# Attention heads' 1 / rms moved from ScalarE to GpSimd, and their turned outputs taken three steps later

**Profiler page.** How to read it: one execution, slowest core, us unless ns; L and a number is a source line. 1 busy time by engine, 2 the same in 40 slices (tenths; PEclk the granted TensorE clock), 3 DMA queues, 4 the chain that set the end, 5 groups by cost and what they waited for, 6 DMA issues and landing times. The chain is left out here.

```text
span 2639.3 us, 48150 instructions; the slowest of 8 cores (2625.7 to 2639.3 us)
## 1 busy us (share of the span) xinstructions
PE 2373.8 (90%) x16914; PEld 1234.7 (47%) x17046; DVE 1119.2 (42%) x1595; ACT 1608.6 (61%) x2038; POOL 102.4 (4%) x124
## 2 busy tenths in 40 slices
PE   7988884888888888888888878999999999999998
PEld 3433432555555555555555543444444444444444
DVE  4887873444443435444344442323232323232322
ACT  3888887999998999999999961212121212122221
POOL 1212120000000000000000000000000000000000
PEclk9999997999999999999999998999999999999999
DMA  8445346121334221111111027353435353535241
GB/s 173 132 125 160 114 107 194 40 43 34 60 65 89 62 67 28 41 45 37 41 41 41 19 64 224 88 152 88 152 88 153 87 152 88 153 87 163 80 132 64
DMA packets 251341, 249.13 MB, mean 94 GB/s; under 512 B 10340, under 2 KB 209636, under 8 KB 249608
## 3 DMA queue, kind: packets, MB, share of 16 engines
q1 hardware_dynamic: 243944, 220.72, 28.9%
q0 software_dynamic: 7072, 25.17, 6.1%
q10 hardware_dynamic: 96, 0.16, 0.0%
HBM read 220.83 MB, written 69.75 MB: 110 GB/s over the span
## 5 line engine op out<-in xcount | busy, mean ns | idle before, releaser
L732 ACT ACTIVATE sb_PT<-ps_s,sb_farb 128x1024 bf16<-128x1024 f32 x840 | 857.8, 1152 | 26.6 <-PE ps_s L676 26.2
L691 PE MATMUL ps_o<-sb_Vt,sb_PT 128*128 128x129 bf16 x8192 | 655.7, 222 | 25.1 <-DVE sb_oo L775 12.1
L691 PEld LDWEIGHTS ps_o<-sb_Vt,sb_PT 128*128 128x128 bf16 x8192 | 472.3, 98 | 264.9 <-issue 260.4
L676 PE MATMUL ps_s<-sb_qT,sb_kT 64*128 64x512 bf16 x2048 | 404.7, 384 | 109.3 <-ACT sb_P L727 39.5
L1024 ACT ACTIVATE sb_sg<-ps_pg 128x512 f32<-128x512 f32 x176 | 105.1, 597 | 474.4 <-PE ps_pg L954 474.3
L1078 DVE TENSOR_TENSOR sb_actT<-ps_pu,sb_sg 128x512 bf16<-128x512 f32 x176 | 121.7, 692 | 478.7 <-PE ps_pu L962 472.7
L973 PE MATMUL ps_po<-sb_wd,sb_actT 128*128 128x512 bf16 x1377 | 307.8, 379 | 1.6
L765 DVE TENSOR_TENSOR sb_PT<-sb_P,sb_strip 128x1024 bf16<-128x1024 f32 x184 | 218.2, 1222 | 189.7 <-ACT sb_P L727 183.1
L1000 ACT ACTIVATE sb_sg<-sb_hblk 128x1024 f32<-128x1024 f32 x64 | 67.6, 1057 | 343.9 <-DVE sb_hblk L1035 343.9
L312 PE MATMUL ps_pj<-sb_nT,sb_w_in 128*128 128x512 bf16 x1001 | 250.7, 387 | 21.2 <-ACT sb_Vt L384 12.9
L676 PEld LDWEIGHTS ps_s<-sb_qT,sb_kT 64*128 64x128 bf16 x2048 | 123.7, 93 | 252.1 <-issue 222.3
(11 more groups left out here) (107 smaller groups left out, 1793.4 us busy)
## 6 DMA issues: line engine op xcount, KB each, us to landing
sb_wg<-w_gate_b SPq DMA_DIRECT2D x88, 512.0 KB, 4.2
sb_wu<-w_up_b SPq DMA_DIRECT2D x88, 512.0 KB, 5.6
sb_xt<-x SPq DMA_DIRECT2D x32, 512.0 KB, 5.1
sb_hblk<-x SPq DMA_DIRECT2D x32, 512.0 KB, 7.7
out<-sb_hblk SPq DMA_DIRECT2D x32, 512.0 KB, 2.7
sb_A<-a_s SPq DMA_DIRECT2D x32, 256.0 KB, 2.7
sb_U<-u_s SPq DMA_DIRECT2D x32, 256.0 KB, 3.2
sb_H<-h_s SPq DMA_DIRECT2D x32, 256.0 KB, 3.6
```

Of the source, the lines that this page charges most:

```text
L676: m = pe.matmul(k.ps_s[g % NSL][:, w, :], lhsT=k.kT[rows, h, kt * P:(kt + 1) * P], rhs=k.qT[rows, h, qb * TB:(qb + 1) * TB], start=True, s ...
L691: m = pe.matmul(out_region(k, r), lhsT=k.PT[g % NPT][:, w, s * P:(s + 1) * P], rhs=k.Vt[:, kt, h, 0:129], start=(kt == 0 and r % 3 == 0), ...
L732: act.activation(out=k.PT[g % NPT][:], in_=k.ps_s[g % NSL][:], func=AF.Exp, bias=k.farb[:, h, side:side + 1]).then_inc(k.s_p, 1)
```

**Old kernel.**

- times of 3 runs: 2653.2, 2797.91, 2865.25 us (median 2797.91)
- profiled execution, its own time: 2640.73 us
- its span, slowest core: 2639.3 us
- spans of the 8 cores: 2625.7 to 2639.3 us
- TensorE matmuls busy: 2373.8 us (90%)
- ScalarE busy: 1608.6 us (61%)
- VectorE busy: 1119.2 us (42%)
- GpSimd busy: 102.4 us (4%)
- granted TensorE clock, mean of the slowest core: 0.981

**Task.**

```python
def diff_attention(q, k, v, lam, rel_bias, subln_g, lambda_init):
    ...
        attn = jax.nn.softmax(s1, axis=-1) - lam * jax.nn.softmax(s2, axis=-1)
        return jnp.einsum('bhqk,bhkd->bhqd', attn.astype(v.dtype), v)
    ...
    o = rms_norm(o, subln_g) * (1.0 - lambda_init)
    return o.reshape(B, S, H * Dv)
```

**Modification.** GpSimd computes rs in place of ScalarE: it adds 128 * eps to the sum of squares and raises the result to the power of -0.5 by a tensor of that constant. The factor sqrt(128) that this leaves out goes into the gain. The requests for the casts of later weights, which GpSimd issues, are interleaved with this work in one program. TensorE turns the outputs of a unit at close_at + 11 and VectorE takes them at close_at + 12; VectorE's scaling stays at close_at + 6.

```diff
--- before.py
+++ after.py
@@ -181,7 +181,7 @@
     own.link(dve.tensor_scalar(out=k.cst[:, CC_CS2:CC_CS2 + 8], in0=k.tmpc[:, 4:12], scalar1=-16.0, scalar2=None,
                                op0=ALU.mult))
     own.link(dve.tensor_scalar(out=k.cst[:, CC_SG:CC_SG + 1], in0=k.prm[:, PC_SG:PC_SG + 1],
-                               scalar1=(1.0 - LAMBDA_INIT), scalar2=None, op0=ALU.mult))
+                               scalar1=(1.0 - LAMBDA_INIT) * math.sqrt(P), scalar2=None, op0=ALU.mult))
     dve.wait_ge(k.s_gvm, 1)
     for n in range(3):
         dve.tensor_copy(out=k.gv_sb[:, n * 512:n * 512 + gv_cols(n)], in_=gv_bank(k, n)[:, 0:gv_cols(n)]).then_inc(k.s_gv, 1)
@@ -609,15 +609,35 @@
 CAST_AT, CAST_EVERY = 40, 20
 
 
-def pool_casts(k, pool):
-
-    piece = 0
+def cast_pieces(k):
     for src, dst, rows, sem in ((k.w_out_d, k.w_out_b, D, k.d_cast_out), (k.w_gate_d, k.w_gate_b, D, k.d_cast_gate),
                                 (k.w_up_d, k.w_up_b, D, k.d_cast_up), (k.w_down_d, k.w_down_b, D_FF, k.d_cast_down)):
         for r0 in range(0, rows, P):
-            pool.wait_ge(k.s_pv, CAST_AT + CAST_EVERY * piece)
-            pool.dma_start(out=dst[r0:r0 + P, :], in_=src[r0:r0 + P, :]).then_inc(sem, 16)
-            piece += 1
+            yield dst[r0:r0 + P, :], src[r0:r0 + P, :], sem
+
+
+def pool_attn(k, pool):
+
+    def rstd(u):
+        pool.wait_ge(k.s_var, u + 1)
+        if u:
+            pool.wait_ge(k.s_on, u)
+        pool.tensor_scalar(out=k.rs[:], in0=k.var[:], scalar1=P * EPS, scalar2=None, op0=ALU.add).then_inc(k.s_eps, 1)
+        pool.wait_ge(k.s_eps, u + 2)
+        pool.tensor_tensor(out=k.rs[:], in0=k.rs[:], in1=k.mhalf[:], op=ALU.pow).then_inc(k.s_rstdo, 1)
+
+    pool.memset(k.mhalf[:], -0.5).then_inc(k.s_eps, 1)
+    pieces = cast_pieces(k)
+    for g in range(NSTEP):
+        u, kt = divmod(g, NT)
+        if u and kt == close_at(u - 1) + 1:
+            rstd(u - 1)
+        if g >= CAST_AT and (g - CAST_AT) % CAST_EVERY == 0:
+            piece = next(pieces, None)
+            if piece:
+                pool.wait_ge(k.s_pv, g)
+                pool.dma_start(out=piece[0], in_=piece[1]).then_inc(piece[2], 16)
+    rstd(NU - 1)
 
 
 
@@ -704,7 +724,7 @@
         if g < NSTEP:
             scores(g)
             u, kt = divmod(g, NT)
-            if u and kt == close_at(u - 1) + 8:
+            if u and kt == close_at(u - 1) + 11:
                 turn(u - 1)
         if g >= LAG:
             values(g - LAG)
@@ -732,21 +752,12 @@
             act.activation(out=k.PT[g % NPT][:], in_=k.ps_s[g % NSL][:], func=AF.Exp,
                            bias=k.farb[:, h, side:side + 1]).then_inc(k.s_p, 1)
 
-    def rstd(u):
-        act.wait_ge(k.s_var, u + 1)
-        act.activation(out=k.rs[:], in_=k.var[:], func=AF.Ln, scale=1.0 / P, bias=EPS).then_inc(k.s_lnv, 1)
-        act.wait_ge(k.s_lnv, u + 1)
-        act.activation(out=k.rs[:], in_=k.rs[:], func=AF.Exp, scale=-0.5).then_inc(k.s_rstdo, 1)
-
     strip(0)
     for g in range(NSTEP):
         exponentials(g)
         u, kt = divmod(g, NT)
-        if u and kt == close_at(u - 1) + 6:
-            rstd(u - 1)
         if kt == 20 and u + 1 < NU and UNITS[u + 1][1] == 0:
             strip(UNITS[u + 1][0])
-    rstd(NU - 1)
 
 
 def dve_attn(k, dve):
@@ -842,7 +853,7 @@
                 close(u - 1)
             elif kt == close_at(u - 1) + 6:
                 normalize(u - 1)
-            elif kt == close_at(u - 1) + 9:
+            elif kt == close_at(u - 1) + 12:
                 keep_turned(u - 1)
     keep_output(NU - 1)
     close(NU - 1)
@@ -1136,7 +1147,7 @@
         k.d_lru = [sem("d_lru%d" % i) for i in range(2)]
         k.s_strip, k.s_scan2, k.s_car2, k.s_h2, k.s_y = sem("strip"), sem("scan2"), sem("carry2"), sem("h2"), sem("y_lru")
         k.s_farb, k.s_s, k.s_p, k.s_pv, k.s_mul = sem("far_bias"), sem("scores"), sem("exponentials"), sem("values"), sem("biased")
-        k.s_oo, k.s_close, k.s_var, k.s_lnv = sem("oo"), sem("close"), sem("variance"), sem("ln_var")
+        k.s_oo, k.s_close, k.s_var, k.s_eps = sem("oo"), sem("close"), sem("variance"), sem("var_eps")
         k.s_rstdo, k.s_on, k.s_tro, k.s_mixa = sem("rstd_o"), sem("on"), sem("turned"), sem("mixA")
         k.d_gfin, k.d_wout, k.d_wd = sem("d_gfin"), sem("d_wout"), sem("d_wd")
         k.d_h = [[sem("d_h%d_%d" % (i, j)) for j in range(4)] for i in range(2)]
@@ -1198,7 +1209,6 @@
         with st_kv:
             k.strip32 = left(st_kv, "strip32", [P, NH, STRIP_W])
             k.farb = left(st_kv, "farb", [P, NH, 2])
-            pool_casts(k, pool)
             with contextlib.ExitStack() as st:
                 k.PT = [right(st, "PT%d" % i, [P, 2, TB], BF16) for i in range(NPT)]
                 k.P32 = [right(st, "P32_%d" % i, [P, 2, TB]) for i in range(2)]
@@ -1209,6 +1219,7 @@
                 k.on = right(st, "on", [P, 4, P], BF16)
                 k.var = right(st, "var", [P, 4])
                 k.rs = right(st, "rs", [P, 4])
+                k.mhalf = right(st, "mhalf", [P, 4])
                 k.A2 = [right(st, "A2_%d" % i, [P, TB]) for i in range(2)]
                 k.U2 = [right(st, "U2_%d" % i, [P, TB]) for i in range(2)]
                 k.H2 = [right(st, "H2_%d" % i, [P, TB]) for i in range(2)]
@@ -1218,6 +1229,7 @@
                 k.ps_o = psum(st, "o", [P, 3, TB])
                 k.ps_t = psum(st, "t", [P, 4, P], BF16)
                 sp_attn(k, sp)
+                pool_attn(k, pool)
                 pe_attn(k, pe)
                 act_attn(k, act)
                 dve_attn(k, dve)
```

**Outcome.** New time over old: 0.9921, so faster.

| | before | after |
|---|---|---|
| median of 10 runs | 2666.99 us | 2625.61 us |
| lowest and highest | 2641.3 to 2867.29 us | 2620.61 to 2885.44 us |
| profiled execution, span of its slowest core | 2639.3 us | 2637.5 us |
| first to last scores, mean of 8 cores | 1119.4 us (1116.8 to 1124.2) | 1094.4 us (1092.6 to 1097.3) |
| last scores to the end, mean of 8 cores | 1082.3 us (1077.2 to 1086.2) | 1093.1 us (1083.1 to 1111.9) |

The time after is 0.9921 of the time before, 95% interval 0.9897 to 0.9945: faster by 0.8%. Some executions of either kernel are several per cent longer at a lower TensorE clock on one die or both; the ratio leaves them out, while the highest times are such runs and the medians, which differ by 41.4 us, count them in.

A forecast was written before the change was run, and what follows sets the result against it. The prediction took ScalarE's exponentials to bound the attention stage; 31 units x 0.76 us gave 23.6 us off, from a base of 2640.73 to 2653.2 us, so 2625 us, range 2605 to 2780 us.

The forecast's parts named there:

- the forecast's base: Whole kernel: the quick end of before, 2640.73 us in the profile and 2653.2 us timed; minus 24 gives 2617 to 2629.
- What bounds the stage: Attention stage: ScalarE's exponentials run almost without gaps, TensorE waits with slack in every step; whatever stops them moves the end.
- The main cause: Unit's closing: two small activations stop ScalarE, and scores come 0.37 us late behind TensorE's turn, which waits about 1.06 us.
- The sum: Attention stage: 0.76 us off in each of 31 units, 23.6 us in all, with 33 us as a ceiling.
- GpSimd's time: Unit's closing: TensorE finds the heads ready if GpSimd needs at most about 3 us for two operations on 128x4.
- The way to slower: GpSimd's power: at 6 us TensorE would still wait 2 to 3 us per unit; 64 us more, about 2705 us.
- What stays: The copies of the outputs at the unit's end, the exponentials and the feed-forward stage were to stay as before.
- The range: Whole kernel's time: 2605 to 2780 us, leaving room for a run like before's longest, 2865.25 us.

**Why the prediction was right, point by point.**

The time was forecast at 2625 us, 24 us below before; measured were 2625.61 us in the median and a ratio of 0.9921 (0.9897 to 0.9945), which is 15 to 27 us of some 2645. The mechanism held. That forecast and median meet within 1 us is luck: the forecast's base lay anywhere from 2640.73 to 2653.2 us, and the ten times of after lie between 2620.61 and 2885.44 us. A unit below is one head with one block of 512 queries, of which a head has 8; the stage is the time from the first to the last scores.

- **What bounds the stage.** Forecast: ScalarE's row of exponentials. Right in most steps. After the change the exponentials run without a break through the closing of a unit (11 in 11.17 us), and the stage is 25.0 us shorter (1119.4 to 1094.4 us, mean of 8 cores). Near the diagonal it still waits for VectorE's multiplies (0.71 us once in a third block, 0.50 us in a fourth).
- **The main cause.** The gain is a chain broken up: ScalarE's ln and exp for 1 / rms, VectorE's scaling, and TensorE's turn behind them, at which TensorE stood 1.06 us per unit (40.8 us less 8.0 at the end, over 31) and let ScalarE run dry. With the late turn alone the stage became 13.2 us shorter; with the move to GpSimd alone it became 12.6 us longer, as rs through GpSimd comes some 0.6 us later, TensorE then waits 1.55 us at the early turn where it waited 0.97, and more units run at a lower clock (67 of 248 on the 8 cores, before 18); both together gave 25.0 us. So in 24 of the 31 closings the move to GpSimd pays only behind the late turn; in the other 7, in the first two blocks of a head, where var is early, it paid alone (a second block took 33.69 us, before 34.62). Behind the late turn it gave 11.8 us more (1106.2 to 1094.4 us), about the time of the two activations on ScalarE (0.43 us in a unit of a sixth block, which went from 34.26 to 33.83 us).
- **The sum.** Forecast: 31 x 0.76 = 23.6 us. The total was right for the stage, its even spread over the units was not, and that two errors cancelled is luck. At full clock 23 units lost about 0.92 us each (the sixth block of a head went from 34.76 to 33.83 us), more than 0.76, since an exponential was counted at 1.03 us, its share of a merged row. Four of them, from 860.57 us to the start of the small activation behind them at 864.57 us, take 4.00 us, so that six take 6.00 of the 6.95 us and 0.95 us are left. The 4 third and 4 fourth blocks gave only 0.33 and 0.46 us each (34.77 to 34.44, 34.76 to 34.30). 23 x 0.92 + 4 x 0.33 + 4 x 0.46 = 24.3 us. In the third blocks the scaling, 0.68 us of VectorE, stands among the multiplies with the bias. In the fourth blocks the late taking of the turned outputs, 0.48 us of VectorE, now falls among these multiplies, which set the pace there:

```profile
828.83 1.23 DVE L776 TENSOR_TENSOR sb_PT<-sb_P,sb_strip 128x1024 bf16<-128x1024 f32 x1 [0.15 <-ACT sb_P L747]
829.97 0.48 DVE L814 TENSOR_SCALAR sb_qT<-ps_t,sb_cst 128x512 bf16<-128x512 bf16 x1
830.36 2.35 DVE L776 TENSOR_TENSOR sb_PT<-sb_P,sb_strip 128x1024 bf16<-128x1024 f32 x2
```

  These rows are VectorE's timeline of the kernel after. ScalarE's exponential at 831.67 us waits 0.50 us for these multiplies. The forecast did not see this.
- **GpSimd's time.** Forecast: harmless below about 3 us. It takes 0.23 us for adding eps and 1.04 us for the power, and the scaled heads are ready 1.65 us before TensorE turns them (858.34 against 859.99 us). With the power computed twice the stage grew by 5.9 us, not by 31 x 1.15 = 36 us. So GpSimd is hidden in nearly all units, but "below 3 us" was too generous: in the third block of a head the limit is VectorE, which meets the scaling before five multiplies with the bias and stood 1.04 us for the second power. The Trainium skill, TensorE: Matmul & The Clock Gate (Architectural detail: the array is 16× 32×32, not 1× 128×128), says that the queues of ScalarE and VectorE are strict FIFO. The trace agrees: with the power twice the multiplies, whose inputs do not depend on rs, waited behind the scaling until 788.02 us, though the exponentials for the first of them were done at 785.90 us.
- **The way to slower.** Forecast: a power of 6 us on GpSimd. It took 1.04 us, nearly as long as GpSimd's 128x512 multiplies before (1.15 us) though it works on 128x4.
- **What stays.** Forecast: the feed-forward stage, and all else, as before. This is not quite what the runs show. Over the runs that the ratio uses, the mean span of the 8 cores fell from 2632.7 to 2613.8 us, by 18.9 us where the stage gave 25.0; with the late turn alone it fell to 2620.1 us, by 12.6 where the stage gave 13.2. With the power computed twice it fell by 16.2 where the stage gave 19.1, and with the move to GpSimd alone it grew by 16.4 where the stage grew by 12.6. So every kernel with GpSimd seems to lose 3 to 6 us outside the stage, which was timed in one execution of each. One of them is seen: at the end of attention nothing hides rs, and TensorE waits 9.0 us for the last closing, before 8.0 (10.1 with the power twice). The cause of the rest stays open. In the profiled executions the time from the last scores to the end was 1082.3 us before and 1093.1 after, two thirds of the difference from two cores that waited 20.8 and 19.9 us for gate weights; with the power twice it was 1085.5 us, with the late turn alone 1083.3.
- **The range.** Its upper bound of 2780 us was to leave room for a run as long as before's longest (2865.25 us, which lies above it). The median needed none of that room.

**What to carry to other kernels.**

When an in-order engine waits at a step that hangs on three others, first move that step later in its own program; where it does wait, only then is it worth moving work off the engine that bounds the stage, and a slower engine will do. Here the slower engine without the later step cost 12.6 us, and with it gained 11.8 us. Before counting on slack, look at every engine that meets the result in order: TensorE had 1.65 us, VectorE in the third block of a head 0.25 us (the power done at 788.74, the scaling at 788.99 us).

**What the runs showed of the hardware.**

A power on GpSimd costs 1041 ns for 128x4 float32, 4.6 times its addition of the same size (226 ns).

Waits of TensorE and its granted clock came together. The same unit (third block of the second head) by the view of windows (us, then busy us of PE, PEld, DVE, ACT and POOL, mean granted clock, DMA share, GB/s), before,

```profile
783.65:822.13 38.48, 32.64 (x326) 19.66 (x324) 15.80 (x21) 33.34 (x35) 0.99 (x2) 0.93 0.58 117
1068.56:1103.33 34.77, 30.66 (x326) 18.62 (x324) 15.71 (x22) 32.40 (x35) 0.98 (x2) 1.00 0.18 43
```

after,

```profile
781.38:815.82 34.44, 30.96 (x326) 18.77 (x324) 15.80 (x21) 32.17 (x33) 2.34 (x4) 1.00 0.53 126
1054.65:1089.09 34.44, 30.94 (x326) 18.78 (x324) 15.81 (x22) 32.17 (x33) 2.30 (x4) 1.00 0.19 44
```

and with the move to GpSimd alone, the turn at its old step:

```profile
790.94:830.85 39.91, 33.49 (x326) 20.18 (x324) 15.72 (x21) 32.92 (x33) 2.34 (x4) 0.91 0.53 113
1077.92:1113.51 35.59, 32.07 (x326) 19.49 (x324) 15.72 (x22) 32.11 (x33) 2.29 (x4) 0.95 0.18 42
```

The second row of each is the third block of the next head. Where the mean granted clock is below 1.00, part of the unit ran at the lower of TensorE's two levels, 1.2 instead of 2.4 GHz; in the kernel before the unit is 38.48 - 34.77 = 3.7 us longer than its like at full clock. The DMA engines were busier in the first row of each (0.53 to 0.58 against 0.18 or 0.19), but that alone does not do it: after, the unit with 0.53 is as short as its like.

Of the 248 units timed on the 8 cores (31 on each), those below full clock numbered 18 before, 67 with the move to GpSimd alone, 8 with the late turn alone, 8 after and 35 with the power twice. In the two kernels with more of them than before, they stand mostly where TensorE waits longer. Of the 67, 64 lie in blocks 3 to 8 of a head, whose closings wait at the turn, and 3 in the first two blocks, whose closings do not. With the power twice, where TensorE waits 8.8 us in the stage for VectorE's multiplies, after 4.3, and only third blocks are longer at full clock, 25 of the 35 are third blocks, after 2 of the 8. So waits added in one kind of unit brought the lower clock mostly to that kind. Each kernel was profiled in one execution, and why 18 units before and 8 after were hit and the others not stays open.
